# A decoder trunk step on one core: two places for the masked levels of L, gate exponentials ahead of the SiLU, expert dots dealt over more gaps

### Which function is being tuned?

```python
# gated DeltaNet, per chunk
decay = exp(where(lower, G[..., :, None] - G[..., None, :], -inf))
Lm = where(strict, einsum('bhnid,bhnjd->bhnij', k * beta, k) * decay, 0)
X  = triangular_solve(Lm + I, rhs, lower=True, unit_diagonal=True)
# gates
beta = sigmoid(b_raw)
g = -exp(A_log) * softplus(a_raw + dt_bias)
# q, k, v come from a causal convolution and a SiLU
# experts: 8 heads x 16 of 16384 for each row
act = gelu(einsum('td,thkd->thk', xb, u_tab[expert]))   # the "dots"
y   = einsum('thk,thkd->td', gate * act, v_tab[expert])
```

### What does the change do?

- There are two places for the masked copy, the old one and 1024 columns of the buffer of the convolved rows, and level n+2 is masked when level n has been multiplied; level 1 is masked right behind level 0.
- From the second prompt tile on, the exponentials and the logarithm of a tile's gates are done at the end of the tile before, ahead of the SiLU of the convolution, in place of at the tile's start.
- `feed` has three points more in a tile (p, z0, m) and other weights; with an asked tile (one whose expert queries are made in this tile), k and l are weighted apart too.
- The norm of the asked tile is done one level earlier (its statistics at n == 3 and the product at n == 4).

```diff
-POINTS = {"a": 10, "d": 3, "f": 4.5, "t1": 2.6, "z1": 3.8, "t2": 2.5, "z2": 7.7, "t3": 2.9, "z3": 4.1, "t4": 2.9,
-          "z4": 2.9, "t5": 2.0, "z5": 2.9, "y": 1.1, "k": 10.3, "l": 3.6}
-
-ASKED = 15.0
+POINTS = {"a": 9, "d": 4.5, "p": 4, "f": 5, "z0": 2, "t1": 4, "z1": 5, "t2": 5, "z2": 5, "t3": 5, "z3": 5, "t4": 4,
+          "z4": 3, "t5": 3, "z5": 3, "y": 3, "k": 5, "l": 5, "m": 3}
+
+ASKED = {"y": 16, "k": 8, "l": 9}
...
         if ASK.get(e) is not None:
-            points["y"] = ASKED
+            points.update(ASKED)
...
-            bt = pT_flat[:, 0:1024].rearrange("p (h t) -> p h t", h=DH)
+            bts = [flat.rearrange("p (h t) -> p h t", h=DH) for flat in (pT_flat[:, 0:1024], cs_flat[:, 512:1536])]
...
-                            m = t.matmul(bank[hh // 4][0:r, (hh % 4) * P:(hh % 4) * P + r], bt[0:r, hh, 0:r], rhs,
+                            m = t.matmul(bank[hh // 4][0:r, (hh % 4) * P:(hh % 4) * P + r], bts[n % 2][0:r, hh, 0:r], rhs,
...
-                        heads(7, lambda hh: bt[0:r, hh, 0:r], y1, s["ty_ps"])
+                        heads(7, lambda hh: bts[(len(LEVELS) - 1) % 2][0:r, hh, 0:r], y1, s["ty_ps"])
...
+                def decays(i, r):
+                    act.wait_ge(s["soft_in"], i + 1)
+                    ac.activation(gt[0:r, 2, :], gt[0:r, 1, :], ACT.Exp, scale=-1.0)
+                    ac.activation(gt[0:r, 3, :], ab_raw[0:r, DH:2 * DH], ACT.Exp, scale=-1.0)
+                    act.drain()
+                    ac.activation(gt[0:r, 2, :], gt[0:r, 2, :], ACT.Ln, bias=one[0:r, :]).then_inc(s["soft_out"], 1)
...
-                    act.wait_ge(s["soft_in"], i + 1)
-                    ac.activation(gt[0:r, 2, :], gt[0:r, 1, :], ACT.Exp, scale=-1.0)
-                    ac.activation(gt[0:r, 3, :], ab_raw[0:r, DH:2 * DH], ACT.Exp, scale=-1.0)
-                    act.drain()
-                    ac.activation(gt[0:r, 2, :], gt[0:r, 2, :], ACT.Ln, bias=one[0:r, :]).then_inc(s["soft_out"], 1)
+                    if i < 2:
+                        decays(i, r)
...
-                        if ask is not None and n == 4:
+                        if ask is not None and n == 3:
                             act_rms(act, ask)
...
                     if ahead:
+                        decays(i + 1, P)
                         after_conv(i + 1, P)
...
                         v.reciprocal(am[:, 0, :], am[:, 5, :]).then_inc(s["prob_sum"], 1)
+                    feed(i, "p")
...
                     def cut(n):
-                        v.tensor_tensor(bt[0:r, :, 0:r], lt[0:r, :, 0:r],
+                        v.tensor_tensor(bts[n % 2][0:r, :, 0:r], lt[0:r, :, 0:r],
...
-                    v.tensor_tensor(xx[0:r, :, 1, 0:r], ident_b.to_broadcast([r, DH, r]), bt[0:r, :, 0:r], ALU.add)
+                    v.tensor_tensor(xx[0:r, :, 1, 0:r], ident_b.to_broadcast([r, DH, r]), bts[0][0:r, :, 0:r], ALU.add)
+                    cut(1)
                     for n in range(n_lv):
                         feed(i, f"t{n}")
                         dve.wait_ge(s["t_ps"], T0[i] + n + 1)
+                        if n + 2 < (n_lv if sampled else n_lv + 1):
+                            dve.drain()
+                            cut(n + 2)
                         if n == 0:
-                            dve.drain()
-                            cut(n + 1)
+                            feed(i, "z0")
                             if ahead:
                                 x_norm(i + 1, P)
                         else:
-                            if n + 1 < (n_lv if sampled else n_lv + 1):
-                                cut(n + 1)
                             if ahead and n == 4:
                                 conv(i + 1, False, 0, (0, 1, 2))
+                            if ask is not None and n == 4:
+                                dve_norm(dve, ask)
                             if ahead and n == 5:
                                 conv(i + 1, False, 1, (0, 1))
-                            if ask is not None and n == 5:
-                                dve_norm(dve, ask)
                             feed(i, f"z{n}")
...
                     if ahead:
                         conv(i + 1, False, 2, (2,))
+                    feed(i, "m")
```

### What does the profiler show before the change?

One profiled execution on the slowest core, in us unless ns is written; L12 is line 12 of the kernel. 1 busy time (PEld: TensorE's weight loads), 2 busy tenths in 40 slices (PEclk: granted clock), 3 DMA queues, 4 the chain that ended last, 5 costly groups with the idle time before them and its releaser, 6 DMA issues.

```text
span 4110.2 us, 44988 instructions
## 1 busy us (share of the span) xinstructions
PE 3328.9 (81%) x16154; PEld 2636.1 (64%) x16154; DVE 2918.2 (71%) x5957; ACT 1013.7 (25%) x2464; POOL 1912.2 (47%) x1503
## 2 busy tenths in 40 slices
PE   5668998888887777674558999998993999889967
PEld 3557887787776767564446776766872667556633
DVE  0422276979898679878997986986987466774784
ACT  1114242333323232324740221221310110000013
POOL 3100003333445645575556765754665455553561
PEclk9668999999998888887889999999996999999988
DMA  6742438676877987898889999998999799998993
GB/s 171 239 137 100 164 133 309 246 307 245 335 258 282 363 321 269 303 352 343 294 308 370 373 397 356 394 377 324 384 372 397 268 367 380 397 398 328 397 359 129
DMA packets 433624, 1258.20 MB, mean 306 GB/s; under 512 B 61271, under 2 KB 178551, under 8 KB 405738
## 3 DMA queue, kind: packets, MB, share of 16 engines
q0 software_dynamic: 209232, 762.41, 49.6%
q1 hardware_dynamic: 209786, 421.53, 28.5%
q10 hardware_dynamic: 14384, 71.40, 4.4%
HBM read 1194.11 MB, written 86.15 MB: 311 GB/s over the span
## 4 chain that ended last, share of the span: by engine, by line
PE 26%; DMA 16%; DVE 8%; SPq 2%; ACT 1%; POOL 1%; issue 1%; DVEq 0%; ACTq 0%; POOLq 0%
PE pbank L2074 17%; DMA v_blocks<-in_peer_v_dram 8%; DMA g_ffn_sb<-in_peer_v_dram 4%; DMA expert_rows<-in_peer_v_dram,slot_data 3%; PE pbank L2103 3%; DVE expert_rows L424 3%; DVE late_sb L2348 2%; PE pbank L2041 2%; PE pbank L2058 2%; DVE late_sb L2337 2%; POOL expert_rows L362 1%; DMA expert_rows<-in_peer_u_dram,slot_data 1%; PE pbank L2109 1%; SPq L1962 1%; SPq L1948 0%
## 5 line engine op out<-in xcount | busy, mean ns | idle before, releaser
L362 POOL DMA_INDIRECT expert_rows<-in_peer_u_dram,slot_data x1088 | 1522.3, 1399 | 1759.2 <-DVE slot_data L424 1004.6
L424 DVE CUSTOM_DVE_ANT_0 expert_rows<-expert_rows,c_three 128x1024 f32<-128x1024 f32 x1088 | 1287.9, 1223 | 247.8 <-DMA expert_rows<-in_peer_u_dram,slot_data 236.4
L2074 PE MATMUL pbank<-v_blocks,w_chunks 128*128 128x512 f32 x2112 | 964.9, 613 | 140.4 <-DMA w_chunks<-spread_weights 63.6
L2074 PEld LDWEIGHTS pbank<-v_blocks,w_chunks 128*128 128x128 f32 x2112 | 645.6, 310 | 407.6 <-issue 182.3
L2337 DVE SCALAR_TENSOR_TENSOR late_sb<-expert_rows,slot_data,late_sb 128x1024 f32<-128x1024 f32 x320 | 411.9, 1287 | 131.5 <-DMA expert_rows<-in_peer_v_dram,slot_data 124.3
L362 POOL DMA_INDIRECT expert_rows<-in_peer_v_dram,slot_data x320 | 337.9, 1056 | 270.2 <-DVE late_sb L2337 227.9
L2058 PE MATMUL pbank<-late_sb 128*128 128x128 f32 x1536 | 221.5, 295 | 106.6 <-ACT late_sb L2188 102.9
L2348 DVE TENSOR_TENSOR late_sb<-slot_rows,iota 128x1024 f32<-128x1024 f32 x192 | 229.9, 1224 | 101.6 <-ACT slot_rows L2180 71.5
L2058 PEld LDWEIGHTS pbank<-late_sb 128*128 128x128 f32 x1536 | 205.7, 206 | 146.2 <-issue 137.9
L2188 ACT ACTIVATE late_sb<-late_sb,slot_rows 128x128 f32<-128x128 f32 x768 | 243.7, 392 | 96.4 <-DVE late_sb L2348 89.3
L992 PE MATMUL mbank<-cT_sb,w_ring 128*128 128x128 f32 x1536 | 188.4, 287 | 31.9 <-DMA w_ring<-relaid_weights 31.9
(11 more groups left out here) (425 smaller groups left out, 4836.9 us busy)
## 6 DMA issues: line engine op xcount, KB each, us to landing
w_ring<-relaid_weights SPq DMA_DIRECT2D x168, 1024.0 KB, 8.0
v_blocks<-in_peer_v_dram SPq DMA_DIRECT2D x196, 512.0 KB, 13.4
w_chunks<-spread_weights SPq DMA_DIRECT2D x54, 768.0 KB, 24.2
spread_weights<-weight_stage ACTq DMA_DIRECT2D x12, 2048.0 KB, 10.0
spread_weights<-late_sb ACTq DMA_DIRECT2D x12, 2048.0 KB, 10.9
late_sb<-relaid_weights ACTq DMA_DIRECT2D x20, 1024.0 KB, 8.9
expert_rows<-in_peer_u_dram,slot_data POOLq DMA_INDIRECT x1088, 9.2
w_ring<-in_w_in_dram SPq DMA_DIRECT2D x9, 1024.0 KB, 9.1
```

The source lines that it names most:

```text
L362: nc.gpsimd.indirect_dma_start(rows[:, n % RING, :], None, u_tab if kind == "u" else v_tab, bass.IndirectOffsetOnAxis(ap=idx[:, at:at + 1] ...
L424: nc.vector.tensor_tensor_reduce(out=rows[:, n % RING, :], in0=rows[:, n % RING, :], in1=c[:, i % 3, :], scale=1.0, scalar=0.0, op0=ALU.mu ...
L2074: m = t_.matmul(bank[2 * i + b][:, :], w[:, i * P:(i + 1) * P, r], block[:, b * 512:(b + 1) * 512], start=(e == 0), stop=(e == NK - 1))
```

### How long did it take before?

| | before |
|---|---|
| median of 3 runs | 4112.62 us (4111.65 to 4116.72) |
| span of the profiled execution | 4110.2 us |
| TensorE busy | 3328.9 us (81%) |
| VectorE busy | 2918.2 us (71%) |
| ScalarE busy | 1013.7 us (25%) |
| GpSimd busy | 1912.2 us (47%) |
| DMA | 1258.20 MB, mean 306 GB/s |

### What was predicted before the run?

TensorE was taken to lose its mixer-half time waiting behind VectorE's expert dots, neither engine full. Waits cut by 50, 30, 20 and 10 make 110 us, less 50 given back: 4112 less 60 is 4052 us, range 4010 to 4096.

### Faster or slower?

Run time went down by 1.5%.

| | before | after |
|---|---|---|
| median | 4112.68 us | 4046.48 us (4045.25 to 4058.36) |
| ratio | 1 | 0.9845, 95% interval 0.9828 to 0.9863 |
| span of the profiled execution | 4110.2 us | 4044.2 us |
| last residual add of the mixer half starts at | 1871.5 us | 1806.4 us |
| from there to the end | 2238.7 us | 2237.8 us |

The kernel is faster by 1.55%, 66 us, and all of it is gained in the mixer half; the expert half has moved forward whole. The mixer half before ends at 1872 us, by its last residual add (the add of the mixer's output to the rows), and not at about 1840 us.

What follows compares the result with a forecast made beforehand.

Steps and rivals of the forecast that it cites:

- The bound: Mixer half, 300 to 1840 us: TensorE and VectorE hand each other work, neither full; TensorE loses time waiting behind VectorE's expert dots.
- The second place takes 50 us: Mixer levels: masking a level while the one before is still multiplied removes 50 of 55 us of TensorE's waiting.
- Exponentials ahead of the SiLU, and fewer dots there, take 30 of 39.9 us off the gates: Tile's turn in the mixer half: gates came out behind z copy and dots; 30 of 39.9 us of waiting go.
- Fewer dots ahead of the gated rows: Before the output transposes in the mixer half: fewer dots just before the gated rows save 20 of 45.3 us waiting.
- The earlier norm saves 10 us: Norm of the asked tile, mixer half: making it earlier saves 10 of 24.6 us of TensorE's waiting.
- 50 us come back elsewhere: Mixer half: part of the 110 us saved returns as waits, in the z gaps or at the vn rows; 50 given back.
- The sum: Whole kernel: 110 us of waits off, 50 given back, 4112 less 60 is 4052 us.
- The SiLU later by two dots, about 2.3 us, is covered: Tile's turn: SiLU waits for VectorE to begin the next tile, about 2.3 us; TensorE's z products until about 1266.4 cover it.
- The expert half moves forward whole: Second half of the kernel: it keeps its work and only moves forward, by the 60 us.
- The strongest way to slower: Dots dealt into critical gaps, output transposes behind the late SiLU: 5 us a tile over seven tiles, near 4125 us; slower 0.06.

### Why the time was forecast well and its parts were not

The main cause is the dealing of the expert dots. VectorE has one queue, and a result that TensorE waits for stands behind the dots dealt out ahead of it. With only the dealing put back the kernel took 4100.1 us (ratio 0.9970 to the kernel before, against 0.9845 for the whole change); with only the dealing made it took 4069.7 us (0.9894). The front of the tile counts most: with the old pattern only there 4084.8 us (0.9936), with the old pattern only at the end of the tile 4062.7 us (0.9881). The second cause, likely but not shown to the same degree, is the norm of the asked tile (the one whose expert queries are made in this tile) one level earlier: put back alone, 4063.3 us (0.9893, interval 0.9859 to 0.9928, which just touches the 0.9828 to 0.9863 of the whole change). The waits given below are those of TensorE in the mixer half, from 300 us to its end, each from one profiled execution.

**The bound: right.** The prediction said that TensorE loses its time behind VectorE's dots and that neither engine is full. Its waits on VectorE's results did fall, TensorE's idle time by 43.6 us (292.2 to 248.5), and VectorE did the same 1165 us of work in 65 us less.

**The second place takes 50 us: the step that failed.** The prediction took 50 of the 55.2 us of waiting for the masked level off the sum. The wait did fall, to 11.1 us. It was worth nothing that can be measured: with one place and all else as after, the kernel took 4049.0 us against 4046.5, the wait for the masked level was 46.3, and that for the vn rows (the new v rows, which VectorE makes behind the last level) was 8.9 in place of 43.9. With two places TensorE runs through the levels sooner and then stands at the vn rows, which VectorE reaches no sooner, as its dots and masks are the same. All kernels tried agree: the seven with two places waited 33.3 to 49.6 us for the vn rows, the four with one place 7.3 to 11.9. The prediction did name the vn rows as a place where waits would come back, but put them in a lump of 50 us and not against this part. The two places alone, in the kernel before, gave 4106.5 us (0.9982, interval to 1.0002).

**Exponentials ahead of the SiLU, and fewer dots there, take 30 of 39.9 us off the gates: the fewer dots do, the earlier exponentials do not.** The wait fell by 20.7, to 19.2. With the exponentials late again it was 14.0, and the kernel took 4047.8 us; with the exponentials early and the old dots it was 47.0. The prediction put the z copy (ScalarE's copy of the z products) and the dots side by side as what the gates came out behind. The trace of the kernel before already told them apart: at the turn that it looked at, the logarithm was ready at 1270.3 and VectorE took it up at 1276.8, behind twelve dots. In the trace after, it is ready at 1228.7 and taken up at 1238.6, behind eight. ScalarE was the last to arrive at this handoff in only two of the eight turns of the kernel before, by 14.0 us in the first prompt tile, which the change leaves as it was, and by 2.2 in the second; in the other six the dots were last, by 0.5 to 9.5 us. The Trainium skill's page "ScalarE: Activation LUTs", section "What ACT_TABLE_LOAD costs", states about 1283 ns for a table load, and the trace agrees with 1.28 us; it also counts a drain of about 1380 ns to each switch, and here the trace differs: in the kernel before the exponential starts at 1268.38, 1.30 us after the load's start at 1267.08.

**Fewer dots ahead of the gated rows (the mixer's gated output, which TensorE transposes) save 20 us: right in size, the cause in part open.** That wait fell from 54.5 to 34.7 us. With only the dealing made it was 34.9, the whole fall. Yet with all parts but the dealing it was 44.9, and with the old pattern only at the end of the tile 42.3, so some 8 to 10 us of the fall are this share itself, and the rest came with either the dealing or the other parts.

**The earlier norm saves 10 us: right in size in the waits, perhaps too small in the time.** The wait fell by 15.0 us, of which 6.6 came back as other idle time at the same products. Put back alone, the late norm cost 17 us by the medians, some 20 by the ratios, with intervals that just touch. What the late norm costs hangs on the other parts: the wait for it was 24.6 us in the kernel before and 16.2 with only the new dealing, but 36.1 with only the second place and 39.4 with everything else changed. This is the vn rows once more: with two places TensorE comes sooner to the next result of VectorE.

**50 us come back elsewhere: right in size.** The vn rows took 32.0 us, and the residual add of the tile before 24.6 (5.5 to 30.1), in all 56.6. The second was not foreseen. It is most likely the price of the new point p, whose dots stand ahead of that add: in the seven kernels with dots at p the wait was 25.8 to 30.3 us, in the four without 5.5 to 6.4, though p was never undone by itself. It is a good bargain: with the old front part, without p, that wait was 6.2 us but the gates' wait 64.2.

**The sum.** Forecast: 110 off, 50 back, 60 us. Measured: 99.6 off, 56.6 back, 43 us of idle time, and 21.4 us of TensorE's busy time (1279.9 to 1258.5) that the prediction did not have. The same matmuls ran faster, at a mean granted clock of 0.92 in place of 0.90 of the full 2.4 GHz. So the total, 66 us, was close to the forecast 60 partly by luck: a term that was left out filled what the idle time fell short of. And 50 of the 110 us stood on a part that gave nothing that can be measured.

**The SiLU later by two dots, about 2.3 us, is covered: right that it is covered, the delay too small.** In the kernel before the SiLU started as the convolution ended (1257.4); in the trace after it started at 1230.04, 6.4 us behind the convolution's end. Besides the two dots it waits for VectorE's gate inputs and for ScalarE's own exponentials and logarithm, and a load of its table (1.28 us) that had been done while ScalarE was idle now stands ahead of it. TensorE has the z and score products meanwhile: the SiLU ended at 1231.5, the score products ran to 1234.6, and the transposes of the convolved rows followed without a wait.

**The expert half moves forward whole: right,** 2238.7 us before and 2237.8 after.

**The strongest way to slower,** dots dealt into critical gaps and transposes 5 us later in each tile, did not come: from 300 us on TensorE nowhere waited for the SiLU, and the wait of the output transposes fell. One half of its mechanism is there, dots in a gap that became critical (the residual add, 24.6 us), and the fall of the gates' wait outweighed it in the front of the tile.

The Trainium skill's page "Perfetto Trace Analysis", section "Optimization Strategies", advises to optimize the engines that block the critical path when the matmul engine waits for others. The runs agree and sharpen it: the engine that blocked was VectorE, by the order of its work, not ScalarE, and of the waits on VectorE only those counted whose removal did not bring TensorE to VectorE's next late result.

### What carries over to other kernels?

When one engine's queue holds both fillers and results that another engine waits for, try the place of the fillers first: here that alone brought 44 of 66 us. A second buffer let the waiting engine reach the next wait sooner and nothing more that could be measured, since the queue itself got there no sooner. Before crediting a wait as a gain, find the next handoff from the same engine and ask whether that comes earlier. To see who is late at a handoff, compare when its input was ready with when the consumer took it up: when the input already lies ready for some us, as it did here for 6.5 us before the change, making it earlier brings nothing as long as the consumer comes no sooner.

### What did the runs show that was not expected?

- Less idle time did not mean a shorter half. With one place TensorE's idle time in the mixer half was shorter than after (1515 less 1279.0, 236 us, against 248.5), yet its matmuls were busy for 20.5 us longer, at a mean granted clock of 0.91 against 0.92, and the half ended 8 us later:

```profile
300.00:1815.00 1515.00, 1278.98 (x9085) 1169.38 (x9083) 1164.60 (x2897) 496.58 (x1111) 603.42 (x448) 0.91 0.74 278
```

Whether the place of the idle time set the clock was not tried. The time of the whole program differed by only 2.5 us. The expert half, whose code is the same in all eleven kernels, took 2227.5 to 2239.7 us in their profiled executions, so a difference of some us between two single traces shows little.
- The first two products after a wait of 13.64 us took 0.79 us, after one of 3.36 us 0.49 us. The granted clock was 0.50 over the first pair and 1.00 over the second, the two levels of 1.2 and 2.4 GHz. With one place it fell to 0.50 too, about 1 us after its pair had started.
- A run of eight dots behind one another still met its gathers: the eighth waited 2.48 us. VectorE's waits for gathers in the mixer half fell with the smaller shares, from 111.7 to 80.2 us in all. The time does not follow them: with the old front part they were 84.6 us and the kernel lost 37 us, with the old end 103.4 us and it lost 15. How much of the gain is this and how much the place of the dots was still not told apart.
